# Wide own-token and output products, with half of the output product among the last mLSTM units

## The diff under test

Two adjacent slots of 256 columns become one wide unit for the own-token projections, the memory values and the output product: each of the two ring places holds half of the contraction and 512 columns, and one matmul moves 512 columns. The own-token slots are paired across kinds (`PAIRS`). Ring places are no longer taken in turn: a slot takes the place whose last unit ends first (`placed`). The first half of the output product (blocks 0 to 7, mLSTM heads 0 to 3 and the memory heads) becomes two wide units of kind `early` among the eight units of the last `mk` slot, copied out of PSUM by ScalarE; VectorE adds the residual to them after level 5. The units of the last phase now reach over the levels and chunks 0 and 1; the second half of the output product fills chunks 2 to 7. The transposes of the mixed blocks 0 to 7 move from step `d2` to just behind `vt`.

```diff
+MEMK, MEMV, GATE, GK, GQ, MK, OWNP, WEARLY, WOUT = "memk", "memv", "gate", "gk", "gq", "mk", "own", "early", "out"
+
+WIDE = (MEMV, OWNP, WEARLY)
+HALF_K = KT // 2
+
+PAIRS = [(O_XQ, O_XQ + WCOLS),
+         (O_GZ, O_MZ), (O_MQ, O_MO),
+         (O_GZ + WCOLS, O_MZ + WCOLS), (O_MQ + WCOLS, O_MO + WCOLS),
+         (O_GZ + 2 * WCOLS, O_MZ + 2 * WCOLS), (O_MQ + 2 * WCOLS, O_MO + 2 * WCOLS),
+         (O_XZ, O_XZ + WCOLS)]
+XQ, GMZ, MQO, XZ = (OWNP, 0), [(OWNP, i) for i in (2, 6, 10)], [(OWNP, i) for i in (4, 8, 12)], (OWNP, 14)
...
 PHASE = [
-    [(GK, 1), GZ[0], MZ[0], (MK, 0), MQ[0], MO[0]],
-    [(GK, 2), GZ[1], (GQ, 1), (MK, 1)],
-    [(GK, 3), MZ[1], (MK, 2), MQ[1], MO[1]],
-    [(GK, 4), (GQ, 2), (MK, 3), XZ[0], MQ[2]],
-    [(GK, 5), GZ[2], MZ[2], (MK, 4), MO[2]],
-    [XZ[1], (MK, 5)],
+    [(GK, 1)] + both(GMZ[0]) + [(MK, 0)] + both(MQO[0]),
+    [(GK, 2)] + both(GMZ[1]) + [(GQ, 1), (MK, 1)],
+    [(GK, 3), (MK, 2)] + both(MQO[1]),
+    [(GK, 4), (GQ, 2), (MK, 3)] + both(XZ),
+    [(GK, 5)] + both(GMZ[2]) + [(MK, 4)] + both(MQO[2]),
+    [(MK, 5)] + both((WEARLY, 0)) + both((WEARLY, 2)),
 ]
+BETWEEN = {(OWNP, 12): (MK, 4, 2), (WEARLY, 0): (MK, 5, 1), (WEARLY, 2): (MK, 5, 4)}
 SLOTS = BEFORE + [s for p in PHASE for s in p]
-FIRST_OUT = len(SLOTS)
-GROUPS = D_MODEL // WCOLS
-OUT_PARTS = [(0, 1), (2, 2), (3, 3)]
-LATE = FIRST_OUT + GROUPS
-SLOTS += [(WOUT, GROUPS * r + i) for r in range(2) for i in range(GROUPS)]
+LATE = len(SLOTS)
+QUARTER = 4
+OUT_SLOTS = 4
+EARLY_K = 2 * QUARTER
+OUT_PARTS = [(0, HALF), (HALF, HALF + WCOLS), (HALF + WCOLS, D_MODEL)]
+SLOTS += [(WOUT, i) for i in range(OUT_SLOTS)]
...
-UNITS_OF = {GATE: 2, KV: 2, GK: 4, GQ: 2, MK: NC, OWNP: 1, WOUT: 1}
+UNITS_OF = {GATE: 2, MEMK: 2, MEMV: 2, GK: 4, GQ: 2, MK: NC, OWNP: 1, WEARLY: 1, WOUT: 0}
...
+def units_in(kind, n):
+
+    return 0 if kind in WIDE and n % 2 else UNITS_OF[kind]
+
+
+def first_of(slot):
+
+    kind, n = SLOTS[slot]
+    return slot - n % 2 if kind in WIDE else slot
...
 def units_of(slots):
-    return [(s, k, n, part) for s, k, n in slots for part in range(UNITS_OF[k])]
+
+    units = [(s, k, n, part) for s, k, n in slots for part in range(units_in(k, n))]
+    for u in [u for u in units if u[1:3] in BETWEEN]:
+        units.remove(u)
+        units.insert(1 + next(i for i, v in enumerate(units) if v[1:] == BETWEEN[u[1:3]]), u)
+    return units
...
+def placed():
+
+    place, past, held = [], [], {}
+    for s in range(len(SLOTS)):
+        at = s if s < RING else min(held, key=lambda q: (last_unit(held[q]), q))
+        place.append(at)
+        past.append(held.get(at))
+        held[at] = s
+    return place, past
+
+
+PLACE, BEFORE_IT = placed()
...
-FILL_LAST = dict([("vt", 20), ("d0", 50), ("d1", 62), ("d2", 84)])
+FILL_LAST = dict([("vt", 20), ("d0", 50), ("d1", 40), ("d2", 50)]
+                 + [(f"{s}{l}", 14) for l in range(BLOCK_LEVEL, LEVELS) for s in ("b", "t")]
+                 + [(f"{s}{c}", 7.4) for c in range(2) for s in ("r", "y", "s")])
...
-    steps = STEPS if p + 1 < GH else STEPS[:STEPS.index("r0")]
+    steps = STEPS if p + 1 < GH else STEPS[:STEPS.index("r2")]
...
+        y_early = [own[:, c:c + HALF] for c in (O_MO, O_MZ)]
+        x_half = [own[:, c:c + HALF] for c in (O_MQ, O_XQ)]
...
+                if kind in WIDE or kind == WOUT:
+                    dst, ks = wide(w_raw, place), slice(n % 2 * HALF_K, (n % 2 + 1) * HALF_K)
+                    if kind == MEMV:
+                        sp.dma_start(dst, kv_cols[:, ks, XW:2 * XW]).then_inc(w_loaded[place], 16)
+                    elif kind in (WEARLY, WOUT):
+                        quarter, half = out_of(kind, n)
+                        for a, b, head in out_runs(quarter):
+                            sp.dma_start(dst[:, a:b, :], wo_rows[:, head:head + b - a, half * HALF:(half + 1) * HALF])\
+                                .then_inc(w_loaded[place], 16)
...
+                if h == GH - 1:
+                    sp.wait_ge(S["t_turned"], 2)
+                    for i in range(2):
+                        sp.dma_start(x_half[i], x[OWN * P:SEQ, i * HALF:(i + 1) * HALF]).then_inc(S["o_loaded"], 16)
...
-            for s in range(FIRST_OUT + RING, FIRST_OUT + RING + 2):
-                load(s)
...
-            sp.dma_start(x_own[:, :], x[OWN * P:SEQ, :]).then_inc(S["o_loaded"], 16)
...
-            for s in range(FIRST_OUT + RING + 2, len(SLOTS)):
-                load(s)
...
+                elif kind == WEARLY:
+                    act.activation(y_early[n // 2], ps[:, bank, :], ACT.Copy).then_inc(S["unit_out"], 1)
...
+                    advance(cum["vt"][1])
+                    turned_hi(0)
+                    turned_hi(1)
...
-                    split_hi(LATE - 1)
...
                     z_gate(h)
-                    split_hi(LATE)
+                    advance(cum["r0"][1])
                     turned_hi(2)
-                    split_hi(LATE + 1)
+                    advance(cum["s1"][1])
+                    split_hi(LATE + 2)
                     m_first(h)
                     turned_hi(3)
-                    split_hi(LATE + 2)
+                    split_hi(LATE + 3)
                     m_carried(h)
-                    split_hi(LATE + 3)
                     m_square(h)
...
-            OUT_SPLIT = (LATE, LATE, LATE + 1, LATE + 2, LATE + 2, LATE + 3, LATE + 4, LATE + 4)
+            OUT_SPLIT = (LATE + 2, LATE + 2, LATE + 3, LATE + 3, LATE + 4, LATE + 4, LATE + 4, LATE + 4)
...
+                    turned_lo(0)
+                    turned_lo(1)
...
-                    split_lo(FIRST_OUT)
...
+            def early_sums():
+
+                dve.wait_ge(S["o_loaded"], 32)
+                dve.wait_ge(S["unit_out"], unit_of(WEARLY, 2, 0) + 1)
+                for i in range(2):
+                    ins = dve.tensor_tensor(y_early[i], y_early[i], x_half[i], ALU.add)
+                ins.then_inc(S["o_early"], 1)
...
+                    early_sums()
...
+            dve.wait_ge(S["o_loaded"], 48)
+            dve.wait_ge(S["o_early"], 1)
+            for i, (first, last) in enumerate(OUT_PARTS):
+                dve.wait_ge(S["unit_done"], ALL_UNITS + OUT_SLOTS - (0 if i else 1))
+                dve.tensor_tensor(y[:, first:last], out_cols(first, last),
+                                  y_early[first // HALF][:, first % HALF:first % HALF + last - first], ALU.add)\
+                    .then_inc(S["o_y"], 1)
...
+            def by_tokens_wide(dst, s, xh, xl, j):
+
+                k, term = divmod(j, TERMS)
+                if k == HALF_K and term == 0:
+                    pe.wait_ge(w_split, s + 2)
+                wh, wl = (wide(w, PLACE[s + k // HALF_K]) for w in (w_hi, w_lo))
+                return pe.matmul(dst, (xh, xh, xl)[term][:, k, :], (wh, wl, wh)[term][:, k % HALF_K, :],
+                                 start=(j == 0), stop=(j == UNIT - 1))
...
+                        if kind == WEARLY:
+                            pe.wait_ge(S["t_lo"], 2)
...
-                    elif kind == KV:
+                    elif kind == MEMV:
                         cols = slice(part * P, (part + 1) * P)
-                        mm = by_tokens(ps[:, bank, 0:WCOLS], *weights(s), mem_hi[:, :, cols], mem_lo[:, :, cols], j)
+                        mm = by_tokens_wide(ps[:, bank, :], s, mem_hi[:, :, cols], mem_lo[:, :, cols], j)
+                    elif kind == OWNP:
+                        mm = by_tokens_wide(ps[:, bank, :], s, *tokens(OWN * P, P), j)
+                    elif kind == WEARLY:
+                        mm = by_tokens_wide(ps[:, bank, :], s, mx_hi, mx_lo, j)
...
+            LAST = len(MIXED) - 1
+            halves = [(0, HALF), (HALF, D_MODEL)]
+            out_order = [(at, k, term) for a, b in ((8, 12), (12, 14), (14, 15), (15, 16))
+                         for at in halves for k in range(a, b) for term in range(TERMS)]
+            AFTER_M5 = len(halves) * TERMS
+            AFTER_G4 = AFTER_M5 + len(halves) * TERMS
+            CHAIN_STEPS = [f"{s}{c}" for c in range(2, NC) for s in ("r", "y", "s")]
+            IN_CHAIN = len(out_order) - AFTER_G4 - 6
...
+                    (first, last), k, term = out_order[st["out"]]
+                    s = LATE + 2 * ((k - EARLY_K) // QUARTER) + first // HALF
+                    cols = slice(first % HALF, first % HALF + last - first)
+                    wh, wl = (wide(w, PLACE[s])[:, k % QUARTER, cols] for w in (w_hi, w_lo))
...
-                if h == GH - 1 and step in LEVEL_STEPS:
-                    output(IN_LEVELS * (LEVEL_STEPS.index(step) + 1) // len(LEVEL_STEPS))
-                elif h == GH - 1:
-                    output(IN_LEVELS + IN_CHAIN * (CHAIN_STEPS.index(step) + 1) // len(CHAIN_STEPS))
+                if h == GH - 1 and step in CHAIN_STEPS:
+                    output(IN_CHAIN * (CHAIN_STEPS.index(step) + 1) // len(CHAIN_STEPS))
...
+                    turn(0)
+                    project(cum["vt"][0] + 12)
+                    turn(1)
...
```

(71 more changed lines are left out.)

148 lines of the change are left out of this document (60 added, 88 removed).

## The program it belongs to

```python
hn = rms_norm(x, norm_g)
proj = hn @ w_in                                   # 1024 x 1024 by 1024 x IN_COLS
(g_q, g_k, g_v, g_a, g_b, g_z, m_q, m_k, m_v, m_i, m_f, m_o, m_z, x_q, x_z) = split(proj)
o_gdn = rms_norm(gated_delta_rule(conv_silu(g_q, g_k, g_v), ...)) * silu(g_z)   # 6 heads of 128
h_ml = rms_norm(mlstm(m_q, m_k, m_v, m_i, m_f) * sigmoid(m_o)) * silu(m_z)      # 6 heads
kv = rms_norm(mem, mem_norm_g) @ w_mem_kv                                       # 256 memory tokens
o_mem = attention(x_q, kv) * silu(x_z)                                          # 4 heads
mixed = concatenate([o_gdn, h_ml, o_mem])                                       # width 2048
out = rms_norm(x + mixed @ w_out, final_norm_g)                                 # w_out 2048 x 1024
```

## Baseline

| what | us |
|---|---|
| time, median of 3 (lowest to highest) | 589.41 (588.84 to 589.86) |
| span of the profiled execution, slowest core (core 2) | 583.1 |
| spans of the other cores | 576.4 to 582.2 |
| TensorE busy on core 2 | 546.7 (94%), 4883 matmuls |
| VectorE busy | 390.5 (67%) |
| ScalarE busy | 310.0 (53%) |
| mean granted TensorE clock, core 2 | 0.990 |

### Profiler output for the unedited kernel

How to read it: one execution, slowest core, us unless ns; L and a number is a source line. 1 busy time by engine, 2 the same in 40 slices (tenths; PEclk the granted TensorE clock), 3 DMA queues, 4 the chain that set the end, 5 groups by cost and what they waited for, 6 DMA issues and landing times.

```text
span 583.1 us, 11983 instructions; the slowest of 8 cores (576.4 to 583.1 us)
## 1 busy us (share of the span) xinstructions
PE 546.7 (94%) x4883; PEld 493.7 (85%) x4883; DVE 390.5 (67%) x987; ACT 310.0 (53%) x646; POOL 45.6 (8%) x76
## 2 busy tenths in 40 slices
PE   6799989999999999999999999999999999998974
PEld 3567789888999888998899988899888998997864
DVE  3876498727536798447974678655789647766784
ACT  4767564327546166561755716368164763456332
POOL 4411100000001001010010100011000110000001
PEclk9998999999999999999999999999999999998998
DMA  7852054730701525200250053400434302414620
GB/s 187 233 168 74 0 154 145 201 98 2 217 1 30 146 60 147 74 1 13 79 146 2 3 153 81 141 6 2 145 87 125 100 1 72 136 31 146 216 73 36
DMA packets 75576, 54.40 MB, mean 93 GB/s; under 512 B 16561, under 2 KB 73728, under 8 KB 75522
## 3 DMA queue, kind: packets, MB, share of 16 engines
q1 hardware_dynamic: 75378, 53.38, 32.4%
q10 hardware_dynamic: 144, 0.26, 0.1%
HBM read 52.32 MB, written 1.31 MB: 92 GB/s over the span
## 4 chain that ended last, share of the span: by engine, by line
PE 71%; DVE 15%; DMA 5%; ACT 5%; issue 3%; SPq 0%; POOL 0%; POOLq 0%; DVEq 0%; ACTq 0%
PE ps L1602 27%; PE ps L1596 24%; DVE w_lo L1058 6%; PE ps L2022 3%; ACT w_hi L743 2%; PE ps L1753 2%; PE ps L1617 2%; DMA w_raw<-in_w_in 2%; DMA x_in<-in_x 2%; PE ps L2035 1%; PE ps L2001 1%; PE ps L2008 1%; DVE block_step L1358 1%; DVE ex L1242 1%; PE ps L1901 1%
## 5 line engine op out<-in xcount | busy, mean ns | idle before, releaser
L1602 PE MATMUL ps<-w_hi,xn_hi 128*128 128x256 f32 x512 | 152.0, 297 | 0.1
L1602 PE MATMUL ps<-w_lo,xn_hi 128*128 128x256 f32 x512 | 147.9, 289 | 0.0
L1602 PE MATMUL ps<-w_hi,xn_lo 128*128 128x256 f32 x512 | 147.7, 288 | 0.0
L1058 DVE TENSOR_TENSOR w_lo<-w_raw,w_hi 128x512 fp32r<-128x512 f32 x172 | 111.5, 683 | 10.3 <-ACT w_hi L743 9.8
L1602 PEld LDWEIGHTS ps<-w_hi,xn_hi 128*128 128x128 f32 x512 | 97.4, 190 | 1.4 <-DVE w_lo L1058 0.8
L1602 PEld LDWEIGHTS ps<-w_lo,xn_hi 128*128 128x128 f32 x512 | 97.5, 190 | 0.3
L1602 PEld LDWEIGHTS ps<-w_hi,xn_lo 128*128 128x128 f32 x512 | 97.3, 190 | 0.6
L1596 PE MATMUL ps<-xn_hi,w_hi 128*128 128x512 f32 (+1 forms) x240 | 90.4, 377 | 1.4 <-DVE w_lo L1058 1.4
L1596 PE MATMUL ps<-xn_lo,w_hi 128*128 128x512 f32 (+1 forms) x240 | 89.7, 374 | 0.0
L1596 PE MATMUL ps<-xn_hi,w_lo 128*128 128x512 f32 (+1 forms) x240 | 89.7, 374 | 0.0
L743 ACT ACTIVATE w_hi<-w_raw 128x2048 fp32r<-128x2048 f32 (+1 forms) x44 | 82.3, 1876 | 7.2 <-DMA w_raw<-in_w_out 5.3
(11 more groups left out here) (330 smaller groups left out, 1041.5 us busy)
## 6 DMA issues: line engine op xcount, KB each, us to landing
w_raw<-in_w_in SPq DMA_DIRECT2D x19, 1024.0 KB, 6.3
w_raw<-in_w_in SPq DMA_DIRECT2D x24, 512.0 KB, 5.4
x_in<-in_x SPq DMA_DIRECT2D x8, 512.0 KB, 9.3
w_raw<-in_w_mem_kv SPq DMA_DIRECT2D x4, 1024.0 KB, 7.8
w_raw<-in_w_out SPq DMA_DIRECT2D x8, 512.0 KB, 4.5
w_raw<-in_w_out SPq DMA_DIRECT2D x4, 640.0 KB, 4.8
x_in<-in_mem SPq DMA_DIRECT2D x2, 512.0 KB, 5.4
w_raw<-in_w_out SPq DMA_DIRECT2D x4, 256.0 KB, 4.9
```

Of the source, the lines that this page charges most:

```text
L1058: ins = dve.tensor_tensor(low, w_raw[at], w_hi[at].bitcast(F32), ALU.subtract)
L1602: return pe.matmul(dst, (xh, xh, xl)[term][:, k, :], (wh, wl, wh)[term][:, k, :], start=(j == 0), stop=(j == UNIT - 1))
```

## A guess before measuring

The prediction took TensorE to bound the phases, and the chain through TensorE and VectorE the end from the last head's recurrence on. It summed 589.4 - 3.9 - 3.0 + 2.0 + 0.4 = 584.9 us, range 580.5 to 589.5.

## On the chip

The kernel takes 620.74 us (median of 5 runs, 617.59 to 631.74) where the one before takes 589.66 us on the same chip: 1.05 times as long, 95% interval 1.0456 to 1.0545. Two of the five runs (629.0 and 631.74 us) stood in a slower state of the chip that shows in some runs of any kernel, so the ratio is that of the others, whose median is 618.9 us. The forecast was 584.9 us.

What follows compares the result with a forecast made beforehand.

Steps and rivals of the forecast that it cites:

- The wide product saves 3.9 us on TensorE: Own-token units, memory values and output: 336 wide matmuls, each 0.012 us less than a pair of narrow ones, 3.9 us saved.
- TensorE bounds the kernel in the phases: In the phases TensorE is busy for 94% of the span, and narrow and wide matmuls both run without gaps.
- The recurrence gains 3 us: Recurrence: 3 us credited of the roughly 7 us that six chunks with splits and late output slots stand above bare pace.
- The load of 5.58 us that stood in the chain before: Recurrence: output slots loaded only when the first ones come free put 5.58 us of DMA in the chain.
- issues all loads before the recurrence and leaves two slots of four to split in it: Recurrence: all weight loads leave before it and only two of four slots are split in it; part of the 3 us credit.
- the 2.7 that the forecast gave a bare chunk: Recurrence: a chunk with its own matmuls and VectorE steps alone takes about 2.7 us, estimated from one chunk's pieces.
- 2 us for the early units and the residual sums: Last head: early units split soon after their transposes and residual sums between two VectorE levels cost 2 us together.
- The way to the other side: Most phases, memory queries, early units: wide units free places late, TensorE waits 8 to 9 us, about 591 us; slower: 0.15.
- 0.4 us more: At the end of the kernel the last two column parts become ready at once, costing 0.4 us.

Runs made afterwards that it cites:

- projections' half: Wide own-token units and memory values with the change's pairs and ring places, output product as before, against the kernel before: 602.53 us, ratio 1.0252.

## Looking back

### Why the prediction was wrong

The cause of the loss is that the change made weights late for the steps that need them: they come through a ring of four places, one sync queue and fixed orders on ScalarE and VectorE, and there their loads and splits wait for each other and stand ahead of each head's own chain. Built up from the kernel before, the times are 1.0042 with the slot order alone, 1.0252 with the whole projections' half, and 1.05 with everything. On 588 us that is 2.5 us for the order, 12 us for wide units and their ring places, and 15 us for the output product's half; the last two differ by less than their intervals. With the projections and values made narrow again inside the whole change 8.5 us came back (1.0355). Within the output product's half, the early units, the wide second half, the earlier transposes and the new fill were not told apart.

**"The wide product saves 3.9 us on TensorE" was mis-sized by half or more.** The forecast set 0.227 us for one matmul of 512 columns, from the key and value products (`gk`) of all tokens, against 0.119 for one of 256. Taken from the first matmul of a stretch to the chain's next one at the full clock, four wide ones of the own-token units take 1.014 us where eight narrow ones took 1.036 (medians of all such stretches on the eight cores): 0.006 us for a pair, not 0.012. Twelve wide ones of the memory values take 2.847 us where 24 narrow ones took 2.958, 0.009 for a pair. In the recurrence two wide ones of the output product take 0.689 us, as four narrow ones did. That makes an estimate of 1 to 2 us for 336. Why own-token ones are slower, 0.231 us (median of the distances) against 0.227 for the `gk` units, no run shows. TensorE's busy time rose by 12 us even so, with more of it at the lower clock.

**"TensorE bounds the kernel in the phases" is the step that failed: the sum had no term for its waits.** It is bound by TensorE only as long as every slot is split when its unit comes and every head's chain runs beside it. A wide unit needs two slots and frees two places at its end. At the slot behind the memory queries that made a wait of 6.0 us, where 1.1 us stood: values end at 99.8 us, the load takes 7.4, the high part 1.9 and the low part 2.5 us, and only 5.9 us of other work is left. With projections and values narrow again, this stage was back at its 161.0 us (168.9 with the change). Heads 1 and 4 took 6.8 and 6.0 us more with the change. There the pair brings eight low quarters, 4.9 us, in front of the masked inverses on VectorE where four with 2.5 us stood; with the slot order alone, all units narrow, head 1 took 4.1 us and head 4 2.9 us more, and 1.8 us of each is work that moved there. With projections and values narrow head 4 still took 81.7 us, 3.7 more than with the order alone, and the cause of that stays open. The sum put nothing for any of this; the start of the kernel and these two heads together took 20.7 us more.

**"The recurrence gains 3 us" came out as a loss of 7.7 us** (33.5 against 25.8). The load of 5.58 us that stood in the chain before is gone, as was said. But that the change "issues all loads before the recurrence and leaves two slots of four to split in it" did not hold: the units reach over chunks 0 and 1, so the last slot's load leaves ten us into the recurrence, and 13 low quarters stand in it where 18 stood, not eight. The chain now meets two high parts that ScalarE makes late, one in chunk 0 (3.0 us of wait for its low part) and one in chunk 4 (2.7 to 3.0 us). Both loads had landed 3 to 5 us earlier. Chunks 0 and 1 also hold units now. On one core with 6.8 us of low clock there they take 8.1 and 5.7 us where 3.2 and 3.6 stood. The five behind them take 18.8 where 19.0 stood: the last two gained 2.3 us and came down to 3.1 and 2.8, near the 2.7 that the forecast gave a bare chunk, and the late high part took it back. With the units ended ahead of the recurrence it took 26.6 us, but head 5 took 4.6 us more and the ratio was 1.0503.

**"2 us for the early units and the residual sums" was mis-sized by far.** Head 5 takes 86.9 us; with the projections' half alone it took 75.9, and only 1.2 us of the 11 is work that moved there. The first early unit waits 3.4 us for low parts that stand behind five low quarters. The exchange of the block inverses, 64 KB each way, stands behind loads that wait for that unit and behind their 2 MB: 13.0 us from the inverse to the masked inverses against 9.2 us (medians over the cores), and TensorE waits 2.9 to 6.0 us for it. The residual sums themselves cost 1.3 us on VectorE.

**The waits can't be taken out one by one.** The low parts of the mixed blocks made ahead of the weights' took 2.4 us from the first wait and head 5 was 3.8 us shorter, but the recurrence 0.9 us longer, and the ratio of 1.0496 shows no gain. Loads held behind the exchange made it 4.3 us in place of 13.0, but VectorE stood for the held slot instead, and the ratio was 1.0512. These two and units that end before the recurrence, all together, left it at 1.0513; VectorE stood 5.0 us for the held slot on one core there. What stays open is whether the early half could pay with a fifth ring place or with weights split in advance; it was not tried.

**The clock was no term of the sum.** With the change a core runs 45 us at the lower of the two granted levels, 1.2 GHz, against 8 us before, and the low stretches follow the waits: 1.00 up to 105 us, a gap of 6.0 us, then 0.77 up to 120 us. A matmul of 256 columns in such a stretch takes 0.213 us in place of 0.120, and one of 512 columns 0.425 in place of 0.231, so 36 us more of it cost at most 36 x (1 - 0.120/0.213) = 16 us, half of the loss, as an upper bound that takes TensorE as busy throughout. No run took the clock away alone, so its share isn't shown closer. By it a wait of 3 to 6 us can come out dearer than itself. The Trainium skill, "TensorE: Matmul & The Clock Gate", section "What's actually happening", has it that the clock is gated by how busy TensorE has lately been, with full speed as the state that activity earns; the trace agrees in that, with 0.77 from 105 to 120 us, where the gap of 6.0 us stands.

**The way to the other side had been named, at 591 us:** wide units that free two places together and late, in most phases and at the early units. That is what happened at the start of the kernel and at the early units, while heads 2 and 3 lost nothing (72.8 and 75.1 us against 73.4 and 75.7). Its price came from the waits alone, 8 to 9 us. It left out that a late chain moves the levels too, that small exchanges share the queue, and the clock. With that the range of 580.5 to 589.5 us held none of it.

**What held:** one late DMA wait left the recurrence, and the end is not longer; from the last `y` on it takes 14.3 us against 14.8, where the forecast had 0.4 us more.

### What to carry to other kernels

Before a unit is made wider, write down for each of its slots when its place comes free, when the load lands and when the splits are done, and compare that with the work that TensorE has left; merged units shorten the lead and save little work, here 1 to 2 us. A saving of a few per cent of a matmul's time must be read over whole stretches of the product that changes, up to the next matmul of the chain, and a new wait on TensorE should be priced with the slower clock that may stand behind it. In queues of fixed order (sync, VectorE, ScalarE) ask of each added load or split which small step of the critical chain stands behind it, and do not expect one mended wait to come back as time while others stand next to it.

### What the runs showed of the hardware

- 64 KB that left on the sync engine's queue right behind 2 MB of weight loads landed after 7.71 us, 0.2 us behind the last of these loads; alone on it they took 1.9 us.
- Matmuls of 128 x 512 in fp32r ran at 0.227 us each (median of the distances at the full clock) in the `gk` units, at 0.228 in the memory values and at 0.231 in the own-token units, and two of 256 columns at 0.240 us. Over whole stretches with the step to the chain's next matmul, two of 256 columns cost 0.006 to 0.009 us more than one of 512, or nothing where they stand in twos.
- In the kernel after, the granted clock fell to half at waits of 3.0 to 7.0 us and came back after stretches of 3.4 to 10.2 us. At the wait for the `gq` slot (5.0 to 7.0 us) this is seen on all eight cores. Of the waits of 1.4 to 1.5 us, the one in head 1 had such a stretch behind it on seven of eight cores, and one in head 4 at about 465 us on one of eight.
